# The first FFN block of a decoder layer in two groups of 11 activation tiles, with the freed memory as landing slots

## The edit

The 22 activation tiles are made in two groups of 11. After each group its 11 halves of output weights run, and their sums are added to `h` at once, so `h` is added to twice; the output weights are stored again by group, with the last tile of each group half filled. `aH` and `aL` hold 11 tiles instead of 22, and `a32` and `sg` are one buffer. Of the memory left over, three slots are free through the whole kernel, one from the end of the key stage up to the `uq` tiles, and one from the end of the block up to the `uq` tiles. The four slots in the ends of `aH` and `aL`, the spare slot, and the four that came free at the end of the block go away. The positions of the modulation tiles in the order, and the point at which `wukT` and `wuvF` are loaded, move.

```diff
-HIDDEN_SLOT_AHEAD, KEYS_SLOT_UNTIL = -1, 7
+KEYS_SLOT_UNTIL = 8
 NW = 3
+
+
+GT = FT // 2
+IN_HALVES, OUT_HALVES = 2 * GT, GT
+HALVES = 2 * (IN_HALVES + OUT_HALVES)
+OUT_CHUNKS = (OUT_HALVES + 1) // 2
+GROUPS = ((0, 0), (1, IN_HALVES + OUT_HALVES))
+
+
+def first_halves():
+
+    order = []
+    for g, base in GROUPS:
+        order += [(("ffn1_in", GT * g + jj), base + 2 * jj, 2) for jj in range(GT)]
+        order += [(("ffn1_out", OUT_CHUNKS * g + c), base + IN_HALVES + 2 * c, min(2, OUT_HALVES - 2 * c))
+                  for c in range(OUT_CHUNKS)]
+    return order
+
+
+FFN1 = first_halves()
+FIRST = [n for _, n, _ in FFN1]
+HALF = [(c, e) for c, n, halves in FFN1 for e in range(halves)]
...
-DVE_AFTER = (0, 3, 5, 8, 10, 13, 15, 17, 19, 23, 25, 28)
-
-PE_AFTER = (1, 3, 4, 6, 8, 11, 13, 15, 17, 20, 23, 26, 29, 30, 31, 32)
+DVE_AFTER = (0, 2, 4, 6, 8, 12, 17, 19, 21, 23, 25, 29)
+
+PE_AFTER = (1, 3, 5, 7, 9, 11, 14, 18, 20, 22, 24, 27, 30, 31, 32, 33)
 
 PE_LATE = 4
 
 CROW_AT = 7
 
-DVE_AT = {2 * f + 1 + k: (i, k) for i, f in enumerate(DVE_AFTER) for k in range(4)}
-PE_AT = {2 * f: ADA_FIRST + i for i, f in enumerate(PE_AFTER[:-PE_LATE])}
-MOD_AT = {2 * PE_AFTER[4 * i + 3] + 1: ADA_PARTS[2 + i] for i in range(3)}
+DVE_AT = {FIRST[f] + 1 + k: (i, k) for i, f in enumerate(DVE_AFTER) for k in range(4)}
+PE_AT = {FIRST[f]: ADA_FIRST + i for i, f in enumerate(PE_AFTER[:-PE_LATE])}
+MOD_AT = {FIRST[PE_AFTER[4 * i + 3]] + 1: ADA_PARTS[2 + i] for i in range(3)}
...
+        sg = put("sg", [P, 2, T])
+        a32 = sg
+        us0 = put("us0", [P, KT, 2])
         wH = put("wH", [P, NW, SLOT // 2], F32R)
         wL = put("wL", [P, NW, SLOT // 2], F32R)
         AH = area[0]
-        aH = put("aH", [P, FT, T], F32R)
-        aL = put("aL", [P, FT, T], F32R)
-        sg = put("sg", [P, 2, T])
-        a32 = put("a32", [P, 2, T])
-        spare = put("spare", [P, SLOT])
-        us0 = put("us0", [P, KT, 2])
-        assert area[0] <= 229344
+        aH = put("aH", [P, GT, T], F32R)
+        aL = put("aL", [P, GT, T], F32R)
+        LONG = area[0]
+        assert LONG + 4 * 4 * SLOT <= 229344
...
-        hidden_slots = {}
-        for part, name in enumerate(("aL", "aH")):
-            for e in (1, 2):
-                hidden_slots[part, (room[name][1] - 4 * SLOT * e) // (4 * T)] = len(ring)
-                ring.append(sb(f"ring_{name}{e}", [P, SLOT], at=room[name][0] + room[name][1] - 4 * SLOT * e))
...
+        keys_slot, early_slot, late_slot = len(ring), len(ring) + 1, len(ring) + 2
+        ring += [sb("ring_keys", [P, SLOT], at=room["corec"][0]), sb("ring_early", [P, SLOT], at=LONG),
+                 sb("ring_late", [P, SLOT], at=LONG - 4 * SLOT)]
+        long_slots = range(len(ring), len(ring) + 3)
+        ring += [sb(f"ring_long{e}", [P, SLOT], at=LONG + 4 * SLOT * (1 + e)) for e in range(3)]
+        ring_in += [sem("ring_keys_in"), sem("ring_early_in"), sem("ring_late_in"), *[sem(f"ring_long{e}_in") for e in range(3)]]
...
-        until = {keys_slot: names.index(("ffn1_out", KEYS_SLOT_UNTIL))}
-        until.update({k: names.index(("uq", 0)) for k in after_slots[0:2]})
-        for (part, tile), k in hidden_slots.items():
-            until[k] = names.index(("ffn1_in", tile - HIDDEN_SLOT_AHEAD))
+        until = {keys_slot: names.index(("ffn1_out", KEYS_SLOT_UNTIL)), early_slot: names.index(("uq", 0)),
+                 late_slot: names.index(("uq", 0))}
...
-        free = [(-BEFORE, k, None) for k in (*range(RING), spare_slot)]
-        for (part, tile), k in hidden_slots.items():
-
-            free.append((-BEFORE, k, None) if part == 0 else (-BEFORE + names.index(("ffn1_in", 0)) - 1 / tile, k, (kn_ps, NPG)))
-        free += [(2 * len(SPLIT), k, (half_used, 2 * len(SPLIT))) for k in after_slots]
+        free = [(-BEFORE, k, None) for k in (*range(RING), *long_slots)]
+        free.append((-BEFORE + names.index(("ffn1_in", 0)) - 0.1, early_slot, (nsum_done, NPG)))
+        free.append((HALVES, late_slot, (half_used, HALVES)))
...
-                if (name, i) == ("ffn1_out", 8):
-
-                    sp.wait_ge(half_used, 2 * FT)
-                    sp.dma_start(wukT[:, :, :].rearrange("p k n -> p (k n)"), x["ukT"]).then_inc(in_kvw, 16)
-                    sp.dma_start(wuvF[:, :, :].rearrange("p k n -> p (k n)"), x["uv"]).then_inc(in_kvw, 16)
...
+                if (name, i) == ("lat", 0):
+
+                    sp.wait_ge(half_used, HALVES - OUT_HALVES)
+                    sp.dma_start(wukT[:, :, :].rearrange("p k n -> p (k n)"), x["ukT"]).then_inc(in_kvw, 16)
+                    sp.dma_start(wuvF[:, :, :].rearrange("p k n -> p (k n)"), x["uv"]).then_inc(in_kvw, 16)
...
+                    if j >= 2:
+                        act.wait_ge(al_done, j - 1)
+                    f(sg[:, j % 2, :], PS[:, 2 * (jj % 3) + 1, 0:T], ACT.Silu).then_inc(sil_done, 1)
+                    hi(n + 4)
+                    act.wait_ge(prod_done, j + 1)
+                    f(aH[:, jj, :], a32[:, j % 2, :], ACT.Copy).then_inc(ah_done, 1)
+                    hi(n + 5)
...
+            for g, base in GROUPS:
+                for jj in range(GT):
+                    j, n = GT * g + jj, base + 2 * jj
+                    dve.wait_ge(sil_done, j + 1)
+                    v.tensor_tensor(a32[:, j % 2, :], sg[:, j % 2, :], PS[:, 2 * (jj % 3), 0:T], ALU.mult).then_inc(prod_done, 1)
+                    column(n, n + 4)
+                    column(n + 1, n + 4)
+                    lo(n + 4)
+                    dve.wait_ge(ah_done, j + 1)
+                    v.tensor_tensor(aL[:, jj, :], a32[:, j % 2, :], aH[:, jj, :].bitcast(F32), ALU.subtract).then_inc(al_done, 1)
+                    lo(n + 5)
...
+                if g == 0:
+                    shifted(GF1)
+                    half_gate(GF1)
+                for e in range(OUT_HALVES + 1):
+                    n = base + IN_HALVES + e
+                    if e:
+                        if n in DVE_AT:
+                            dve.wait_ge(half_used, n + 1)
+                        column(n, n + 3)
+                        lo(n + 3)
+                    for m in range(KT):
+                        if 8 * e < GT * (m + 1) <= 8 * (e + 1):
+                            dve.wait_ge(half_used, n + 1)
+                            b = OUT_BANKS[m % 4]
+                            v.scalar_tensor_tensor(out=h[:, m, 0:SEQ], in0=PS[:, b, 0:SEQ], scalar=mod[:, KT * GF1 + m, 0:1],
+                                                   in1=h[:, m, 0:SEQ], op0=ALU.mult, op1=ALU.add)
+                            v.scalar_tensor_tensor(out=h[:, m, S0:T], in0=PS[:, b, S0:T], scalar=mod[:, KT * GF1 + m, 1:2],
+                                                   in1=h[:, m, S0:T], op0=ALU.mult, op1=ALU.add).then_inc(res_done, 1)
+                            if g and m == 2:
+                                shifted(SM)
+                                scales(1)
...
+            for g, base in GROUPS:
+                for jj in range(GT):
+                    j = GT * g + jj
+                    if j == 1:
+                        pe.wait_ge(krT_sb, 1)
+                        pe.wait_ge(nsq_done, NPG)
+                    for part in range(2):
+                        n = base + 2 * jj + part
+                        pe.wait_ge(w_lo, n + 1)
+                        if g and jj < 3:
+                            pe.wait_ge(res_done, (6, 8, 8)[jj] if part == 0 else (7, 8, 8)[jj])
+                        if part == 0 and jj >= 3:
+                            pe.wait_ge(prod_done, j - 2)
+                        for kt in range(KT):
+                            if n == 0:
+                                pe.wait_ge(u_ready, kt + 2)
+                            c = slice(P * kt, P * kt + P)
+                            i_ = product(PS[:, 2 * (jj % 3) + part, 0:T], (wH[:, n % NW, c], wL[:, n % NW, c]),
+                                         (uH[:, kt, :], uL[:, kt, :]), kt == 0, kt == KT - 1)
+                        i_.then_inc(half_used, 1)
+                        if n in PE_AT:
+                            ada(PE_AT[n])
+                for e in range(OUT_HALVES):
+                    n = base + IN_HALVES + e
                     pe.wait_ge(w_lo, n + 1)
-                    if part == 0 and j >= 3:
-                        pe.wait_ge(prod_done, j - 2)
-                    for kt in range(KT):
-                        if n == 0:
-                            pe.wait_ge(u_ready, kt + 2)
-                        c = slice(P * kt, P * kt + P)
-                        i_ = product(PS[:, 2 * (j % 3) + part, 0:T], (wH[:, n % NW, c], wL[:, n % NW, c]),
-                                     (uH[:, kt, :], uL[:, kt, :]), kt == 0, kt == KT - 1)
+                    if e < 2:
+                        pe.wait_ge(prod_done, GT * g + GT - 1)
+                        pe.wait_ge(al_done, GT * g + min(8 * (e + 1), GT))
+                    for i in range(8):
+                        m, k = divmod(8 * e + i, GT)
```

(181 more changed lines are left out.)

## The program it belongs to

```python
D_MODEL, SEQ, DEC_BATCH, D_FF = 1024, 256, 8, 2816

def _swiglu(x, w_in, w_out):
    up, gt = jnp.split(x @ w_in, 2, axis=-1)
    return (jax.nn.silu(gt) * up) @ w_out

def _decoder_layer(x, c, pos, attn_fn, conv_buf, wts):
    sf1, cf1, gf1, sm, cm, gm, sf2, cf2, gf2 = _adaln(c, wts['w_ada'], wts['b_ada'])
    h = x + 0.5 * gf1 * _swiglu(_modulate(_rmsnorm(x, wts['g_norm_ffn1']), sf1, cf1),
                                wts['w_ffn1_in'], wts['w_ffn1_out'])
    u = _modulate(_rmsnorm(h, wts['g_norm_mix']), sm, cm)
    q_a, kv_a, k_pe, glu_in, gate_logits = _split_in(u @ wts['w_in'])
    ...
    merged = jax.nn.sigmoid(g_a) * a_out + jax.nn.sigmoid(g_b) * b_out
    h = h + gm * (merged @ wts['w_out'])
    y = h + 0.5 * gf2 * _swiglu(_modulate(_rmsnorm(h, wts['g_norm_ffn2']), sf2, cf2),
                                wts['w_ffn2_in'], wts['w_ffn2_out'])
    return y, kv_lat, k_rope, new_buf
```

## Where the time went without the edit

| | |
|---|---|
| time, median of 3 | 499.25 us |
| the profiled execution | 499.07 us, span 497.3 us on its slowest core (492.0 to 497.3) |
| busy share PE / DVE / ACT / POOL | 91% / 54% / 35% / 8% |
| bytes moved | 151.13 MB, mean 304 GB/s |
| chain that ended last, by engine | PE 68%, DMA 21%, DVE 8%, ACT 2% |
| end of the first FFN block's last matmul in the chain | 283.1 us |

### Profiler output for the unedited kernel

One profiled execution on the slowest core, in us unless ns is written; L12 is line 12 of the kernel. 1 busy time (PEld: TensorE's weight loads), 2 busy tenths in 40 slices (PEclk: granted clock), 3 DMA queues, 4 the chain that ended last, 5 costly groups with the idle time before them and its releaser, 6 DMA issues.

```text
span 497.3 us, 7723 instructions; the slowest of 8 cores (492.0 to 497.3 us)
## 1 busy us (share of the span) xinstructions
PE 450.1 (91%) x3214; PEld 319.0 (64%) x3214; DVE 268.2 (54%) x455; ACT 172.7 (35%) x283; POOL 38.7 (8%) x53
## 2 busy tenths in 40 slices
PE   0989999999999999999999999998997987998664
PEld 0756778999999999999998844343553442332111
DVE  2324699778888689887877352489363222000001
ACT  4434777634444444443323322133281012010000
POOL 3021000000000000000120300191200000000000
PEclk9999999999999999999999999999999998999999
DMA  8999999997999989999599999999999999999992
GB/s 187 337 329 337 332 335 295 282 327 223 293 330 247 289 213 309 322 334 315 167 313 331 306 329 334 338 321 336 328 328 333 333 339 334 339 338 319 336 331 87
DMA packets 23633, 151.13 MB, mean 304 GB/s; under 512 B 3773, under 2 KB 4318, under 8 KB 7214
## 3 DMA queue, kind: packets, MB, share of 16 engines
q1 hardware_dynamic: 22584, 147.79, 92.2%
q0 software_dynamic: 512, 2.36, 1.7%
q10 hardware_dynamic: 502, 0.49, 0.3%
HBM read 150.33 MB, written 0.42 MB: 303 GB/s over the span
## 4 chain that ended last, share of the span: by engine, by line
PE 68%; DMA 21%; DVE 8%; ACT 2%; issue 1%; SPq 0%; DVEq 0%; ACTq 0%
PE PS L1305 14%; PE PS L1306 13%; PE PS L1307 13%; DMA ring<-in_ffn_out 10%; PE PS L1442 9%; DMA ring<-in_up 6%; PE PS L1330 4%; DMA ring<-in_ada 4%; PE PS L1432 2%; DMA wukF<-in_uk 2%; PE PS L1657 1%; PE PS L1429 1%; PE PS L1566 1%; PE PS L1493 1%; PE PS L1542 1%
## 5 line engine op out<-in xcount | busy, mean ns | idle before, releaser
L1305 PE MATMUL PS<-uH,wH 128*128 128x258 f32 x352 | 100.9, 287 | 0.2 <-issue 0.2
L1306 PE MATMUL PS<-uL,wH 128*128 128x258 f32 x352 | 99.7, 283 | 0.0
L1307 PE MATMUL PS<-uH,wL 128*128 128x258 f32 x352 | 99.3, 282 | 0.0
L1305 PEld LDWEIGHTS PS<-uH,wH 128*128 128x128 f32 x352 | 66.3, 188 | 5.0 <-issue 4.3
L1307 PEld LDWEIGHTS PS<-uH,wL 128*128 128x128 f32 x352 | 66.8, 190 | 0.0
L1306 PEld LDWEIGHTS PS<-uL,wH 128*128 128x128 f32 x352 | 66.6, 189 | 0.0
L883 DVE SCALAR_TENSOR_TENSOR wL<-ring,crow 128x1024 fp32r<-128x1024 f32 x48 | 58.7, 1222 | 3.8 <-PE PS L1307 3.2
L1442 PE MATMUL PS<-ring,u 128*64 128x512 f32 (+1 forms) x232 | 53.2, 602 | 3.0 <-DVE u L1284 2.1
L1305 PE MATMUL PS<-aH,wH 128*128 128x258 f32 x176 | 50.2, 285 | 0.9 <-DVE wL L944 0.9
L1307 PE MATMUL PS<-aH,wL 128*128 128x258 f32 x176 | 49.7, 282 | 0.0
L1306 PE MATMUL PS<-aL,wH 128*128 128x258 f32 x176 | 49.6, 282 | 0.0
(11 more groups left out here) (336 smaller groups left out, 648.4 us busy)
## 6 DMA issues: line engine op xcount, KB each, us to landing
ring<-in_ada SPq DMA_DIRECT2D x17, 1024.0 KB, 15.3
ring<-in_ffn_out SPq DMA_DIRECT2D x15, 1024.0 KB, 28.2
ring<-in_ada_dve SPq DMA_DIRECT2D x12, 1024.0 KB, 10.2
ring<-in_ffn_in SPq DMA_DIRECT2D x11, 1024.0 KB, 11.0
ring<-in_gate SPq DMA_DIRECT2D x7, 1024.0 KB, 25.7
ring<-in_up SPq DMA_DIRECT2D x6, 1024.0 KB, 27.8
ring_spare<-in_ada SPq DMA_DIRECT2D x5, 1024.0 KB, 12.3
ring_aL<-in_ffn_in SPq DMA_DIRECT2D x4, 1024.0 KB, 19.8
```

The costliest lines, as they stand in the source:

```text
L1305: mm(dst, a[0], b[0], start=start, stop=False)
L1306: mm(dst, a[0], b[1], start=False, stop=False)
L1307: return mm(dst, a[1], b[0], start=False, stop=stop)
```

## On the chip

Faster: a run takes 0.84% less time than it did.

The changed kernel took 494.95 us (median), the kernel before 498.72 us beside it. The ratio is 0.9916, with an interval from 0.9901 to 0.9932: 0.84% faster, or 4.2 us of 498.72. So the time fell, but by less than half of what was forecast. Two of the ten timed executions of the changed kernel were slow ones (527.15 and 544.63 us) that the ratio leaves out and the median does not. The profiled execution took 493.83 us, with a span of 492.0 us on its slowest core.

The account below looks back on a forecast made before the run. Bounds: TensorE through the first FFN block, with transfers short of slots, then transfers from about 250 us to the end. A 9.3 us lead, some lost in the queue, gave about 9 us less: 490.0 us, from 486.0 to 497.0.

Parts of the forecast that it names:

- extra landing slots: Late in the first FFN block: about ten slots usable where seven were left, so the zb tiles mostly land earlier.
- The size of the lead: Transfers' lead built inside the block: three slots of 1.05 MB at 337 GB/s, an estimated 9.3 us.
- the stalls at the switch: Second half of each group's output weights waits for the last aL: perhaps 1 us each, called small.
- The strongest case against the forecast: VectorE holds up TensorE in every tile; block ends 12 us later, about 502 us; chance of slower overall 0.11.
- TensorE's work at the end: After 426 us an estimated 48 us of TensorE work is left, so TensorE still ends slightly ahead of the transfers.
- the middle: Middle of the kernel: a lead near ten survives if the queue stays deeper; uq took 17.5 us to land.

## Looking back

### Why the gain came, and why it was less than half of the forecast

**The main cause of the gain is the extra landing slots.** The forecast said that the transfers idle inside the block for want of slots, that this comes back at the end, and that extra slots turn it into a lead. With the early slot and two of the long slots shut in the second half of the block the kernel took 506.83 us, a ratio of 1.0171 to the kernel before. With the slots shut and the key and value weights (2 MB, which need no slot) also issued ahead of the block's last output weights the ratio was 1.0076. With the slots open, and these weights left where they were, it is 0.9916. So the slots are worth 1.6%, 8.0 us of 498.6, even when the kernel without them has the kinder order of loads, and they are the cause of the gain: in both orders the two groups without the slots are slower than the kernel before.

**The size of the lead was right where it is built.** The estimate was 9.3 us from three slots. At 250 us the transfers were 2.77 MB ahead of those of the kernel before, 8.3 us at 334 GB/s.

**The failed step is the one that let the stalls at the switch drop out of the sum.** The forecast gave each group's wait for the last `aL` perhaps 1 us, called it small, and took nothing off for it. Measured, the first group's switch makes TensorE wait on no core and the second's 2.0 us on every core, so the two together are as long as was thought. What was wrong was to take it that such a stall costs nothing at the end. Slots come free when TensorE and VectorE are done with them, so a late block delays the transfers of the weights behind it (zb, za and uq). With `aL` written ahead of the work for later tiles in each group's last tile, the pause was gone, the block's last sum was added at 282.5 us instead of 285.8 us, and the kernel took 492.0 us instead of 494.95 us, ratio 0.9881 instead of 0.9916: 1.7 us by the ratios and 3.0 us by the medians, of the 5 us that were missing. Taking the pause away from a kernel that also had another order of the slots for the lat tiles gave 0.9887 for 0.9923, or 1.8 us. Two more things were not seen. A turned modulation, moved by the new positions in the order to the last activation tile of the second group, stands ahead of `aL` on VectorE, besides the column step and the low half. And on three of eight cores a stretch at half clock follows the pause.

**VectorE was feared for too much.** The strongest case against the forecast was VectorE holding up TensorE in every tile, for 12 us. From 105 us to the end of the block it held it up at one tile for 2.0 us and at one other for 0.3 us: from 175 to 250 us TensorE was busy for 75.00 of 75 us.

**TensorE's work at the end was put somewhat low, without harm.** The forecast estimated 48 us of it after 426 us. The trace of the kernel before has 52.62 us from 426.43 us on. The changed kernel still ends on a transfer, of 32.69 us, with 3.75 us of TensorE work behind it.

**The lead did not survive the middle whole.** The forecast held that a lead of about ten fits into the queue there, since a uq tile took 17.5 us to land. At 324 us 2.6 us of the 8.3 us were left, and 5.6 of 8.8 us with the pause gone. In the changed kernel a uq tile took 5.3 us to land, and 8.4 us without the pause, so most of the queue ahead was used up. Giving the first uq tile its slot some 6 us sooner changed nothing in the time (0.9923).

**What stays open.** Without the pause the gain is 5.9 us by the ratio and 6.6 us by the medians, for 9.25 forecast, so 2.7 to 3.3 us are missing for a cause that is not shown. The lead there is 8.8 us at 250 us and 5.6 us at both 264 and 324 us: the loss falls in 250 to 264 us, at a mean of 247 GB/s for 322 before. Moving the key and value weights ahead did not settle it (0.9869, interval 0.9815 to 0.9922). Small rows (`corec`, `rows`, `stT`) are loaded in that stretch, at 195 GB/s with the engines fully busy in one window. That they alone do it is doubtful: the kernel before loads them too, some 11 to 13 us later, and its rate falls at most to 294 GB/s after that (272 to 276 us, mean of the eight cores), where the changed kernel's falls to 192 GB/s (256 to 260 us). Their part was not tried.

### What to carry to other kernels

When transfers set the end, count a change of memory in slots times tile time, and then read whether any engine's pause moves the moment at which those slots come free: here a pause of 2.0 us ahead of the release of slots cost 1.7 to 3.0 us at the end, although TensorE is not what ends last. At each switch from producing tiles to consuming them, write the last operand ahead of all work for later tiles. When work is put in a new order, look for loads that need no slot: where slots were short, 2 MB of them behind waiting tiles cost 0.95%.

### What was not expected of the hardware

After the pause of 2.0 us the granted clock fell to its lower level for a while on three of the eight cores alone (0.57, 0.57 and 0.68 in 256 to 260 us), where TensorE ran 21 to 24 matmuls in 4 us; the three cores that were busy throughout that window at full clock ran 35 or 36. On core 0 matmuls at half clock, 1.2 GHz, took 0.21 us for 0.12 us, over 3.3 us: 3.3 x (1 - 0.12 / 0.21) = an estimated 1.4 us lost on top of the pause. In the kernel in which only the lat tiles' slots were put in another order, with the same pause, it fell on two cores (5 and 7, 0.57 each; above it was 0, 2 and 5). The Trainium skill's page "TensorE: Matmul & The Clock Gate", section "What's actually happening", says that the clock passes at 2.4 or 1.2 GHz by how busy the array has been recently. The trace agrees on three cores, where the clock fell behind the pause; on the other five the same pause was followed by no fall.
